# A rebuilt projection front for a hybrid Fourier and attention layer on eight cores: DFT by decimation, six PSUM banks, keys in units of four tiles

## The chip, the cores and the metric

The kernel runs on the 8 cores of one Trainium2 chip (trn2), with no exchange between them. The time is the device time of the slowest core, in microseconds. Engines are named as in the profile: PE (TensorE matmul), PEld (its weight load), DVE (VectorE), ACT (ScalarE), POOL (GpSimd), SP (SyncE, which issues the loads; its queue is SPq).

## What is computed

One layer over 2048 latent tokens and 256 context tokens, width 1024, in float32.

```python
h = rmsnorm(x, norm_g) * (1 + scale) + shift          # scale, shift, gate from silu(c) @ w_mod + b_mod
p = h @ w_in                                          # 512 q | 128 k | 128 v | 512 gate_a | 512 u | 512 gate_f
q, k = rope(rmsnorm_heads(p_q)), rope(rmsnorm_heads(p_k))     # 8 query heads, 2 key heads of 64
k, v = concat(k, k_ctx), concat(v, v_ctx)             # context: the same weights, own scale and shift
attn = softmax(q k^T / 8) v                           # 2304 keys
z = real(fft2(u, over 2048 positions and 128 channels of each of 4 groups)) @ w_f
y = concat(attn * silu(gate_a), z * silu(gate_f)) @ w_o
out = rmsnorm(x + gate * y, final_g)
```

## The kernel before

**Tiling.** Each core computes the keys and values of all 2304 tokens (18 tiles of 128, in nine pairs g = 0 to 8; pair 8 is the context), and the queries, gates, Fourier rows and output of its own 256 tokens. `project` is the front: everything up to the queries, keys, values, Fourier rows and gates. `attend` then runs four blocks of two heads over nine pairs of key tiles, and a last stage multiplies by w_o. Each engine has a hand-written instruction order; semaphores tie them together.

**Keys and values.** The transposed tokens xt arrive tile by tile (ring of six). ACT rounds one to xt_hi (`xt_high`, L402), POOL or DVE subtracts the rest (`xt_low`, L340 and L613), and PE runs 24 matmuls a tile on the pieces (`split_matmul`, L75 to L77). The result of pair g goes to PSUM bank g % 2. DVE's `evacuate` multiplies by each token's 1/rms and adds the bias (L650). ACT squares the keys, DVE sums them by head, POOL multiplies by the gain and takes the power -0.5 (`key_gain`, L350), DVE rotates (L679 to L664), ACT doubles, PE transposes (`key_transpose`, L902), and ACT and DVE split the result into high and low parts (`key_high` L438, `key_low` L692). A pair's key steps run two to four pairs behind its matmuls.

**1/rms of the tokens and the DFT.** The tokens also arrive by rows, in x_fold: five loads of 2 MB into the two buffers xf, tiles t = 0 to 3 with four quarters each, and t = 4 (named FT) with the core's own 256 tokens and the 256 of context. ACT squares them with a row sum (`squares`, L409), DVE and POOL make rstd. For the DFT over positions ACT scales two quarters (`fold_scale`), DVE adds them to the other two (`fold_pairs`, L626) and makes an even and an odd sum (`fold_sums`, L634, L635). PE then multiplies by cosine and sine tables: `dft`, 72 fp32 matmuls of 130 or 128 columns (L915 to L919), at four places between the key and value pairs.

**The rest of the front.** PE runs the context pair in fp32 (L886), transposes the own rows, and multiplies by w_q (`queries(0)` and `(1)`, L942); then 32 fp32 matmuls `fourier_in` (L968), eight `gate_rows` of 24 matmuls, `channel_mix` (L980), and, among them, 20 products for the row maxima of attention block 0 (L1117, reduced by DVE at L1124), which the first softmax needs. DVE accumulates the output gate from eight rows of w_mod (`gate_row`, L1084): three in the front and five in attention block 0.

**What sets the order around the change.** SP issues the loads in program order and stops at each wait: a later load can't pass one whose buffer is not free. ACT, DVE and POOL likewise run their lists in order; the change rewrites all five lists. The context weights (`context_weights`, L454) overwrite w_kv on ACT before pair 8.

## Time and profile before

| | us |
|---|---|
| median of 3 runs (lowest, highest) | 359.01 (358.45, 359.65) |
| the profiled execution | 356.53 |
| its span, core 5 (the slowest) | 354.5 |
| spans of cores 0 to 7 | 347.9, 341.0, 340.1, 347.6, 351.6, 354.5, 349.4, 344.8 |
| granted TensorE clock of cores 0 to 7 | .921 .940 .929 .926 .857 .857 .924 .925 |
| first key and value matmul, core 5 | 30.77 |
| last matmul of queries(1), core 5 | 156.60 |
| first attention score matmul (L1368), core 5 | 213.24 |
| busy in the span: PE, DVE, ACT, POOL | 302.8, 222.2, 150.0, 150.8 |

The front is the time to the first L1368; what follows is attention and output. Busy time is a sum over the span; a stretch is read from the windows, and who held whom from the timeline's bracket (idle time before the instruction, and its releaser).

### The profile page before, as it was taken

To read this page: it belongs to the slowest core of one execution; us is meant where nothing else is said; L and a number is where in the kernel's file an instruction comes from. 1 tells how busy PE (TensorE), PEld (TensorE's weight loads), DVE (VectorE), ACT (ScalarE), POOL (GpSimd) and SP (SyncE) were. 2 spreads that over 40 slices of the span, in tenths; PEclk is the share of its full clock that TensorE was granted. 3 is DMA by queue.
4 is the path that set the end of the run, shared out by engine and by line. 5 is a ranking of instruction groups with operands and counts; after the bars stand their busy time and mean duration, and the time that the engine had idled before them with its cause. 6 is when DMAs were issued, how large, how long until landed. Compare 5 with 4: busy or idle time off the path is not lost.

```text
span 354.5 us, 4208 instructions; the slowest of 8 cores (340.1 to 354.5 us)
## 1 busy us (share of the span) xinstructions
PE 302.8 (85%) x1581; PEld 213.1 (60%) x1581; DVE 222.2 (63%) x329; ACT 150.0 (42%) x240; POOL 150.8 (43%) x95
## 2 busy tenths in 40 slices
...
GB/s 159 305 337 344 327 321 343 329 322 193 32 319 36 320 149 258 39 12 107 2 172 292 248 2 146 362 25 2 329 86 233 6 0 0 0 2 0 0 0 118
DMA packets 12406, 55.60 MB, mean 157 GB/s; under 512 B 1083, under 2 KB 1507, under 8 KB 11236
## 3 DMA queue, kind: packets, MB, share of 16 engines
...
HBM read 54.30 MB, written 1.05 MB: 156 GB/s over the span
## 4 chain that ended last, share of the span: by engine, by line
PE 46%; DVE 21%; issue 10%; DMA 9%; ACT 6%; SPq 3%; POOL 3%; DVEq 0%; POOLq 0%; ACTq 0%
DMA xf<-in_x_fold 7%; PE bank_pair L1381 6%; PE bank_pair L1117 5%; PE bank_pair L942 5%; PE bank_pair L968 5%; DVE w_o_lo L1294 4%; PE bank_pair L1368 3%; PE bank_pair L75 3%; PE bank_pair L76 3%; PE bank_pair L77 3%; PE bank_pair L1369 3%; ACT square L409 2%; PE bank_pair L886 2%; DMA w_gate<-in_w_mod 2%; DVE gate_acc L1084 2%
## 5 line engine op out<-in xcount | busy, mean ns | idle before, releaser
L1124 DVE TENSOR_REDUCE chunk_max<-bank_pair 128x1 f32<-128x512 f32 (+1 forms) x80 | 48.6, 634 | 34.2 <-PE bank_pair L1117 33.4
L1179 POOL TENSOR_TENSOR prob_sum<-prob_sum,prob 128x1024 f32<-128x1024 f32 x20 | 53.2, 2661 | 23.2 <-DVE prob_sum L1179 21.0
L1224 ACT ACTIVATE prob<-bank_pair 128x1024 f32<-128x1024 f32 x36 | 36.8, 1026 | 59.9 <-PE bank_pair L1369 59.7
L75 PE MATMUL bank_pair<-w_kv_hi,xt_hi 128*128 128x256 f32 x128 | 38.6, 301 | 9.3 <-DVE w_kv_lo L606 6.5
L1381 PE MATMUL bank_pair<-prob,v 128*64 128x512 f32 x144 | 43.1, 679 | 0.0
L340 POOL TENSOR_TENSOR xt_lo<-xt,xt_hi 128x1024 fp32r<-128x1024 f32 x8 | 20.5, 2567 | 52.8 <-ACT xt_hi L402 52.8
L1117 PE MATMUL bank_pair<-keys,q_hilo 128*128 128x512 f32 (+1 forms) x80 | 36.8, 470 | 3.1 <-DVE chunk_max L1124 2.8
L76 PE MATMUL bank_pair<-w_kv_lo,xt_hi 128*128 128x256 f32 x128 | 37.7, 294 | 0.0
L77 PE MATMUL bank_pair<-w_kv_hi,xt_lo 128*128 128x256 f32 x128 | 37.5, 293 | 0.0
L359 POOL TENSOR_TENSOR w_lo<-w_raw,w_hi 128x1024 fp32r<-128x1024 f32 x8 | 18.9, 2371 | 38.7 <-ACT w_hi L483 38.7
L1368 PE MATMUL bank_pair<-q_hilo,keys 128*128 128x512 f32 x72 | 32.5, 452 | 0.0
L75 PEld LDWEIGHTS bank_pair<-w_kv_hi,xt_hi 128*128 128x128 f32 x128 | 26.1, 204 | 10.3 <-issue 10.3
L1117 PEld LDWEIGHTS bank_pair<-keys,q_hilo 128*128 128x128 f32 x80 | 17.1, 213 | 23.9 <-DVE chunk_max L1124 14.6
L1369 PE MATMUL bank_pair<-q_negm,keys 65*128 65x512 f32 x72 | 30.3, 420 | 0.0
L76 PEld LDWEIGHTS bank_pair<-w_kv_lo,xt_hi 128*128 128x128 f32 x128 | 26.2, 205 | 0.0
L77 PEld LDWEIGHTS bank_pair<-w_kv_hi,xt_lo 128*128 128x128 f32 x128 | 26.1, 204 | 0.0
L1368 PEld LDWEIGHTS bank_pair<-q_hilo,keys 128*128 128x128 f32 x72 | 15.0, 208 | 14.1 <-ACT prob L1224 6.0
L613 DVE TENSOR_TENSOR xt_lo<-xt,xt_hi 128x1024 fp32r<-128x1024 f32 x8 | 16.1, 2012 | 11.6 <-ACT xt_hi L402 11.6
L409 ACT ACTIVATE square<-xf 128x1024 bf16<-128x1024 f32 x20 | 20.9, 1046 | 5.7 <-DMA xf<-in_x_fold 5.7
L915 PE MATMUL bank_pair<-coef_c,xf 128*128 128x130 f32 x64 | 14.6, 314 | 7.1 <-DVE xf L635 7.1
L75 PE MATMUL bank_pair<-h_hi,w_hi 128*128 128x256 f32 x64 | 20.4, 319 | 0.0
L77 PE MATMUL bank_pair<-h_hi,w_lo 128*128 128x256 f32 x64 | 20.0, 313 | 0.0
...
## 6 DMA issues: line engine op xcount, KB each, us to landing
xf<-in_x_fold SPq DMA_DIRECT2D x5, 2048.0 KB, 14.8
...
```

The source lines that it names most:

```text
L75: pe.matmul(out, lhs_hi, rhs_hi, start=first, stop=False)
L76: pe.matmul(out, lhs_hi, rhs_lo, start=False, stop=False)
L77: return pe.matmul(out, lhs_lo, rhs_hi, start=False, stop=last)
L340: nc.gpsimd.tensor_tensor(k.xt_lo[i % XT_SLOTS][:], k.xt[i % XT_SLOTS][:], k.xt_hi[i % 4][:].bitcast(F32), ALU.subtract).then_inc(s.xt_lo_ ...
L409: nc.scalar.activation(k.square[a % 2][:], k.xf[t % 2][:, a, :], ACT.Square, accum_out=k.stat[:, t, a:a + 1]).then_inc(s.square, 1)
L1117: nc.tensor.matmul(max_bank(k, b, u)[:, 0:MAX_CHUNKS[kc]], block_queries(k.q_hilo, b)[:, qt * P:(qt + 1) * P], k.keys[:, 2 * b // (HQ // H ...
L1124: nc.vector.reduce_max(k.chunk_max[:, qt, kc:kc + 1], max_bank(k, b, u)[:, 0:MAX_CHUNKS[kc]], X_AXIS).then_inc(s.max_free, 1)
L1179: return tensor.tensor_tensor(k.prob_sum[:], before, k.prob[(b * PAIRS + n) % PROBS][:], ALU.add)
L1224: nc.scalar.activation(k.prob[J % PROBS][:], score_out(J)[:], ACT.Exp).then_inc(s.exp, 1)
L1368: nc.tensor.matmul(out, k.keys[:, kvh, 0, keys], block_queries(k.q_hilo, b), start=True, stop=False)
L1369: last = nc.tensor.matmul(out, k.keys[0:HD + 1, kvh, 1, keys], block_queries(k.q_negm, b)[0:HD + 1, :], start=False, stop=True)
L1381: last = nc.tensor.matmul(values_out(b)[e * HD:(e + 1) * HD, :], k.v[:, kvh, 2 * j + e, :], k.prob[J % PROBS][:, e * QB:(e + 1) * QB], sta ...
```

## The change

It rewrites the front. The main parts:

1. **DFT by decimation.** x_fold holds plain tiles of 128 tokens. After `fold_scale` and `fold_pairs`, the new `fold_add` on DVE accumulates the 8 folds, with one factor per core, into two parts of 128x1024: 2, 4, 4, 4 instructions for t = 0 to 3, replacing the 8 of `fold_sums`. PE does 16 fp32 matmuls of 258 columns late in the front, replacing the 72. Only 258 columns of coefficients are loaded.
2. **PSUM.** Key and value pairs use six banks (g % 6) instead of two; q_ps is banks 3 and 2. The context pair 8 has bank 2, so queries(1) waits for its evacuation.
3. **Keys in units** of four tiles (5 units, the order 0, 1, 2, FT, 3): one chain of key steps for each, over one set of buffers.
4. **Loads.** The four w_mod tiles of the scale go first, the row tiles come in the order 0, 1, FT, 2, 3 and each from the third on waits for `fold_add` (s.acc) or the transposes of the own rows.
5. **PE order.** Gate rows 0 to 5 come before the DFT, in the places between the last key units; `fourier_in` follows the DFT. `own_transpose` is ahead of the context pair, which now waits for all of h.
6. **Attention.** The five `gate_row` of block 0 move into the front; w_o_hi is loaded in four pieces; some PSUM pairs change names.

```diff
+KV_BANKS = 6
+ROW_ORDER = (0, 1, FT, 2, 3)
+KEY_ORDER = (0, 1, 2, FT, 3)
+XT_ON_DVE = (1, 3, 5, 7, 9, 13)
+EARLY_GATES = 6
-RING = 5
+RING = 4
-GATE_ROW_AT = {3: 0, 4: 1, 5: 2, 6: 7, 7: 8}
-    q_ps = bank[0:2]
+    q_ps = (bank[3], bank[2])
-        return bank[g % 2].rearrange("p (e n) -> p e n", e=2)
+        return bank[g % KV_BANKS].rearrange("p (e n) -> p e n", e=2)
...
     @block.sync
+        for j in range(4):
+            load_mod(j, 1)
+        sp.dma_start(k.w_kv[:], d["w_kv"]).then_inc(s.w_kv, 16)
+        load_xt(0)
+        load_xt(1)
...
+        load_xt(10)
+        load_xt(11)
+        sp.wait_ge(s.m, 2)
+        load_rows(1)
+        load_rope(0, ROPE_SPLIT, s.rope)
+        load_xt(12)
+        load_xt(13)
+        sp.wait_ge(s.acc, 2)
+        load_rows(2)
+        for i in range(14, KT):
             load_xt(i)
+        sp.wait_ge(s.acc, 6)
+        load_rows(3)
         load_rope(ROPE_SPLIT, KT, s.rope_late)
         sp.wait_ge(s.kv, CTX_G)
         sp.dma_start(k.w_q[:], d["w_query"]).then_inc(s.w_q, 16)
+        sp.wait_ge(s.x_tr, KD // 2)
+        load_rows(4)
...
     @block.vector
+        def fold_add(t):
+            x = rows_in(t)
+            for a in range(2):
+                fold = 2 * t + a
...
+                dve.wait_ge(s.fold_p, fold + 1)
+                for part in range(2):
...
+                    nc.vector.scalar_tensor_tensor(out, x[:, a, :], factor, before, ALU.mult, ALU.add).then_inc(s.acc, 1)
+        evacuate(2)
+        fold_pairs(2)
+        head_sums(2)
+        key_rotate(2)
+        fold_add(2)
+        evacuate(FT)
...
     @block.tensor
+            if g == CTX_G:
+                pe.wait_ge(s.w_ctx, 1)
+                pe.wait_ge(s.h, KD // 2)
...
+        def dft(c):
+            if c == 0:
+                pe.wait_ge(s.acc, 14)
...
+            for part in range(2):
+                last = nc.tensor.matmul(z_ps(c), k.folded[:, part, c * P:(c + 1) * P], k.coef[:, part, :], start=(part == 0),
+                                        stop=(part == 1))
...
         def queries(e):
             pe.wait_ge(s.h, KD // 2)
             pe.wait_ge(s.w_q, 16)
-            pe.wait_ge(s.evac, NG)
+            if e:
+                pe.wait_ge(s.evac, evacuated(FT))
...
+        keys_values(5)
+        keys_values(6)
+        key_transpose(0)
+        keys_values(7)
+        key_transpose(1)
+        for u in range(KD // 2):
+            own_transpose(u)
         keys_values(CTX_G)
         queries(0)
-        key_transpose(CTX_G - 1)
+        key_transpose(2)
         queries(1)
-        key_transpose(CTX_G)
+        key_transpose(FT)
+        gate_in(0)
         query_transpose(0)
         query_transpose(1)
+        gate_in(1)
+        gate_in(2)
+        key_transpose(3)
         query_transpose(2)
         query_transpose(3)
+        gate_in(3)
+        gate_in(4, range(0, 4))
+        gate_in(5, range(4, 8))
+        for c in range(KD):
+            dft(c)
+            if c % 2:
+                max_scores(nc, k, s, pe, 0, 8 + c // 2)
...
-                for c in range(3, KD):
-                    if b == 0 and j == GATE_ROW_AT[c]:
-                        gate_row(nc, k, s, dve, c)
```

**ACT ahead of token tiles 14 and 15.** Before, the two roundings xt_hi_79 and xt_hi_80 from xt_67 and xt_68 (tiles 14 and 15) stood behind pair steps and one `fold_scale`:

```order
L402 ACTIVATE xt_hi_77<-xt_65 128x1024
L429 ACTIVATE k_sq<-kv_86 128x256
L402 ACTIVATE xt_hi_78<-xt_66 128x1024
L438 ACTIVATE keys<-bank_pair 128x2x256
L416 ACTIVATE xf_59<-xf_59,rstd_sign 128x1024 x2
L434 ACTIVATE k_rot_94<-k_rot_94 128x4x64
L402 ACTIVATE xt_hi_79<-xt_67 128x1024
L429 ACTIVATE k_sq<-kv_87 128x256
L402 ACTIVATE xt_hi_80<-xt_68 128x1024
```

In the change, the same two come last here:

```order
L459 ACTIVATE xt_hi_78<-xt_66 128x1024
L474 ACTIVATE xf_60<-xf_60,rstd_sign 128x1024 x2
L486 ACTIVATE k_rot<-k_rot 128x8x64
L481 ACTIVATE k_sq<-kv 128x512
L467 ACTIVATE square_63,stat<-xf_59 128x1024
L467 ACTIVATE square_64,stat<-xf_59 128x1024
L467 ACTIVATE square_63,stat<-xf_59 128x1024
L467 ACTIVATE square_64,stat<-xf_59 128x1024
L506 ACTIVATE w_kv<-w_kv,scale 128x256 x8
L490 ACTIVATE keys<-bank_pair 128x2x512
L459 ACTIVATE xt_hi_79<-xt_67 128x1024
```

Four squares of the own and context rows (xf_59), the eight context weights and a `key_high` of 512 columns now stand ahead of them.

**DVE around the context evacuation.** Before, `evacuate` of pair 7 (first row), its head sums, a rotation and `key_low`:

```order
L650 SCALAR_TENSOR_TENSOR kv_86<-bank_pair,rstd,bias_bc 128x256 x2
L657 TENSOR_REDUCE hstat<-k_sq 128x4
L659 TENSOR_SCALAR hstat<-hstat 128x4
L679 TENSOR_TENSOR k_n<-k_g_90,hrstd 128x256
L683 TENSOR_TENSOR k_sin<-k_n,rope 128x256
L685 TENSOR_TENSOR k_n<-k_n,rope 128x256
L663 TENSOR_TENSOR k_rot_94<-k_n,k_sin 128x4x2x16
L664 TENSOR_TENSOR k_rot_94<-k_n,k_sin 128x4x2x16
L692 TENSOR_TENSOR keys<-bank_pair,keys 64x2x256
L675 TENSOR_TENSOR k_rot_93<-k_g_89,hrstd 128x4x64
L692 TENSOR_TENSOR keys<-bank_pair,keys 64x2x256
```

In the change, from `own_low` to `evacuate(FT)`, the last row, for which queries(1) on PE waits:

```order
L787 TENSOR_TENSOR h_lo<-h,h_hi 128x2048
L729 SCALAR_TENSOR_TENSOR kv<-bank_pair,rstd,bias_bc 128x256 x4
L696 SCALAR_TENSOR_TENSOR xf_60<-xf_60,rstd 128x1024 x2
L740 TENSOR_REDUCE hstat<-k_sq 128x8
L742 TENSOR_SCALAR hstat<-hstat 128x8
L764 TENSOR_TENSOR k_n<-k_g,hrstd 128x512
L768 TENSOR_TENSOR k_sin<-k_n,rope 128x512
L770 TENSOR_TENSOR k_n<-k_n,rope 128x512
L746 TENSOR_TENSOR k_rot<-k_n,k_sin 128x8x2x16
L747 TENSOR_TENSOR k_rot<-k_n,k_sin 128x8x2x16
L716 SCALAR_TENSOR_TENSOR folded<-xf_60,table,folded 128x1024 x4
L729 SCALAR_TENSOR_TENSOR kv<-bank_pair,rstd,bias_bc 128x256 x2
```

Four `fold_add` of 128x1024 (folded), and unit 2's whole rotation, stand ahead of it.

## Rows read from the trace of the kernel before

**Rows 1.** Windows, core 5: stretch, each engine's busy us (xcount), granted clock, DMA share, GB/s.
```profile
28.70:62.00 33.30, 30.73 (x277) 27.98 (x278) 15.68 (x19) 16.96 (x28) 9.09 (x5) 0.90 0.99 331
62.00:120.00 58.00, 43.24 (x327) 41.98 (x325) 44.96 (x80) 37.68 (x65) 34.95 (x31) 0.88 0.64 208
120.00:158.00 38.00, 34.60 (x137) 23.00 (x137) 22.79 (x49) 22.52 (x44) 12.52 (x11) 0.84 0.42 149
158.00:213.30 55.30, 53.14 (x307) 48.76 (x306) 31.28 (x44) 16.33 (x29) 19.73 (x10) 0.79 0.41 134
213.30:247.00 33.70, 33.09 (x115) 16.51 (x114) 26.38 (x30) 15.23 (x17) 20.09 (x8) 0.81 0.43 141
```

**Rows 2.** Timeline of PE: start us, us, what, idle before and its releaser.
```profile
30.77 0.55 PE L75 MATMUL bank_pair<-w_kv_hi,xt_hi 128*128 128x256 f32 x1 [6.49 <-DVE w_kv_lo L606]
...
73.07 0.69 PE L902 MATMUL bank_pair<-table,k_rot 128*128 128x128 f32 x2 [4.76 <-ACT k_rot L434]
...
89.36 0.80 PE L915 MATMUL bank_pair<-coef_c,xf 128*128 128x130 f32 x2 [5.51 <-DVE xf L635]
...
95.23 0.36 PE L75 MATMUL bank_pair<-w_kv_hi,xt_hi 128*128 128x256 f32 x1
...
101.06 0.60 PE L902 MATMUL bank_pair<-table,k_rot 128*128 128x128 f32 x4
...
109.02 0.38 PE L915 MATMUL bank_pair<-coef_c,xf 128*128 128x130 f32 x1 [1.62 <-DVE xf L635]
...
112.69 0.27 PE L902 MATMUL bank_pair<-table,k_rot 128*128 128x128 f32 x1
...
213.24 0.44 PE L1368 MATMUL bank_pair<-q_hilo,keys 128*128 128x512 f32 x1
```

**Rows 3.** The chain of waits, core 5: start us, us, what.
```profile
116.99 3.32 ACT w_kv L454 x8
120.35 7.74 PE bank_pair L886 x32
...
138.97 8.69 PE bank_pair L942 x16
...
169.01 1.06 PE bank_pair L968 x4
...
241.86 3.31 DVE gate_acc L1084
245.20 1.28 DVE gate_acc L1084
```

**Rows 4.** Groups by line and shape, 0 to 213.3 us, core 5.
```profile
L409 ACT ACTIVATE square<-xf 128x1024 bf16<-128x1024 f32 x20 | 20.9, 1046 | 5.7 <-DMA xf<-in_x_fold 5.7
L340 POOL TENSOR_TENSOR xt_lo<-xt,xt_hi 128x1024 fp32r<-128x1024 f32 x8 | 20.5, 2567 | 52.8 <-ACT xt_hi L402 52.8
...
L402 ACT ACTIVATE xt_hi<-xt 128x1024 fp32r<-128x1024 f32 x16 | 16.6, 1047 | 1.4 <-PE bank_pair L77 1.1 <-DMA xt<-in_x_t 0.2
...
L626 DVE SCALAR_TENSOR_TENSOR xf<-xf,rstd 128x1024 f32<-128x1024 f32 x8 | 9.9, 1276 | 0.0
...
L350 POOL TENSOR_TENSOR hrstd<-hstat,minus_half 128x4 f32<-128x4 f32 x9 | 12.7, 1409 | 3.8 <-DVE hstat L659 3.3
...
L650 DVE SCALAR_TENSOR_TENSOR kv<-bank_pair,rstd,bias_bc 128x256 f32<-128x256 f32 x14 | 6.1, 473 | 0.1
```

**Rows 5.** Timeline of VectorE and GpSimd at 162 us.
```profile
161.79 0.69 DVE L722 TENSOR_TENSOR q_sin<-q_n,rope 128x512 f32<-128x512 f32 x1
162.51 2.77 DVE L724 TENSOR_TENSOR q_n<-q_n,rope 128x512 f32<-128x512 f32 x1
...
162.38 2.35 POOL L359 TENSOR_TENSOR w_lo<-w_raw,w_hi 128x1024 fp32r<-128x1024 f32 x1 [1.84 <-ACT w_hi L483]
```

**Rows 6.** Timeline of SyncE's queue and ScalarE around the last row load.
```profile
112.89 0.33 SPq L255 DMA_DIRECT2D xf<-in_x_fold  x1
...
123.14 1.06 ACT L409 ACTIVATE square<-xf 128x1024 bf16<-128x1024 f32 x1 [2.06 <-DMA xf<-in_x_fold]
```

More of the change, by code:

```diff
@@ L793, in _ @@
-        evacuate(CTX_G)
-        head_sums(CTX_G)
-        key_rotate(CTX_G - 1)
-        key_low(CTX_G - 3)
-        key_rotate(CTX_G)
-        key_low(CTX_G - 2)
-        z_shift()
-        nc.vector.memset(k.keys[HD:HD + 1, :, 1, :].bitcast(F32), 1.0).then_inc(s.ones, 1)
-        key_low(CTX_G - 1)
+        xt_low(9)
+        token_mean(0)
+        evacuate(0)
+        fold_pairs(0)
+        head_sums(0)
+        fold_add(0)
+        token_mean(1)
+        key_rotate(0)
+        xt_low(13)
+        evacuate(1)
@@ L802, in _ @@
+        fold_pairs(1)
+        head_sums(1)
+        fold_add(1)
+        token_mean(FT)
+        key_rotate(1)
+        key_low(0)
+        token_mean(2)
+        key_low(1)
+        own_low()
+        evacuate(2)
[4 more added lines that the diff above has]
+        evacuate(FT)
+        head_sums(FT)
+        token_mean(3)
         query_sums(0)
+        key_low(2)
+        key_rotate(FT)
         query_rotate(0)
+        evacuate(3)
+        head_sums(3)
@@ L821, in _ @@
+        for u in range(12, MAX_USES):
             max_reduce(nc, k, s, dve, 0, u)
@@ L894, in key_transpose @@
-        def key_transpose(g):
-            pe.wait_ge(s.k_dup, g + 1)
-            if g == 0:
+                pe.wait_ge(s.h, KD // 2)
+                pe.wait_ge(s.xt[i % XT_SLOTS], 16 * (i // XT_SLOTS + 1))
+                for c in range(KD):
+                    last = nc.tensor.matmul(out, k.xt[i % XT_SLOTS][:, c, :], k.w_kv[:, c, :], start=(c == 0), stop=(c == KD - 1))
+                return last
+            if g == KV_BANKS - 1:
+                pe.wait_ge(s.m_c, 2)
+            elif g >= KV_BANKS:
+                pe.wait_ge(s.evac, g - KV_BANKS + 1)
```

880 lines of the change are left out of this document (432 added, 448 removed).

## The prediction

> **What bounds the kernel now.** I read the windows of core 5 first. From 28.7 us, just ahead of the first key and value matmul, to 213.3, where attention starts, PE is busy 30.73 + 43.24 + 34.60 + 53.14 = 161.7 of 184.6 us [rows 1]. That leaves 22.9 idle, 2.1 of them ahead of the first matmul at 30.77 [rows 2]: so 20.8 within the work. The stretches differ. In 62 to 120 PE idles 14.8 us while no other engine is busy more than 45 of 58: a chain of waits through ACT, DVE and POOL. From 158 on PE is busy 53.1 of 55.3: there only less PE work shortens anything. In attention block 0 it is busy 33.09 of 33.70 [rows 1].
>
> The timeline of PE then says who was late: it waited 6.49 for w_kv_lo at the start, 4.76 for a doubled key (ACT), 5.51 for the DFT's sums (DVE) [rows 2]. So the front's end is a sum: start of the key matmuls + PE's work + PE's waits = 30.8 + 161.7 + 20.8 = 213.3. I forecast the same three terms for the new order. The waits need a walk through the five lists, each instruction at its own duration from the trace, each queue strictly in order.
>
> **Start.** w_kv_lo is now made in pieces of two chunks and the scale's w_mod tiles load ahead of the small Fourier tensors, so the first matmul comes about two us earlier. Bounds: 0, and the 6.49 waited for w_kv_lo now [rows 2], since the weights' pieces still need ACT and DVE in turn. I take 2.1: start at 28.7.
>
> **PE's work.** The DFT loses its 72 matmuls. Tile 1's 16 ran from 109.02 to 112.69, 3.67 us, when PE was warm; tile 2's 16 took 5.5 after a long idle (89.36 to the next pair at 95.23, with four transposes) [rows 2]. 72 at 0.23 are 16.5; at the second rate 25. The new DFT is 16 fp32 matmuls of 258 columns, as wide as `fourier_in`'s, of which each is two records of the profile, four records in 1.06 [rows 3]: 16 x 0.53 = 8.5. I take -8.0 (bounds -16 and -7). The key pairs (5.83 each, 95.23 to 101.06 [rows 2]), the context pair (7.74), the queries (8.69 each) [rows 3], `fourier_in`, the gate rows, the transposes and the maxima stay as many. Work: 161.7 - 8.0 = 153.7.
>
> **PE's waits.** Pairs 0 to 5 run almost without a wait, since six banks let PE leave its results unread; pair 5 ends at about 75.5, where its counterpart before ended at 101.06 [rows 2]. But the other engines' lists are no faster, and what they deferred is now waited for:
>
> *Pair 6, 5.3 us.* Its xt_hi stands on ACT behind the four squares of row tile 1 (1.05 each [rows 4]). Those rows are the load behind some 19 MB: at 331 GB/s [rows 1] 58 us, with SP's stops about 69. The low part of tile 12 on POOL also stands behind unit 0's steps. Pair 6 runs 80.8 to 88.
>
> *Pair 7, 12.3 us.* This is the largest, and the order listings for ACT show it. SP can load the own and context rows only after `fold_add(0)`, which DVE reaches at about 79 (bias copied at 66, then `fold_scale`, four evacuations, two `fold_pairs` of 1.28, the sums, while POOL's 2.57 us subtractions [rows 4] hold DVE). A row load took from its issue at 112.89 to the first square at 123.14 with 2.06 of ACT idle before it: 10.25 [rows 6]. So the rows are there at 89. Then, all on ACT: four squares to 93, eight context weights of 3.32 together [rows 3] to 96.5, `key_high(0)` 1, xt_hi 1.05 to 98.5; then POOL 2.57 to 101 [rows 4]. PE idles 88.7 to 101, pair 7 ends at 108.5.
>
> *Context pair, 5.5 us.* It now waits for all of h: own rows scaled, transposed, eight pieces out on ACT, about 114. Then 7.7, and queries(0) 8.7 to 129.7.
>
> *key_transpose(2), 6.5 us.* Behind h on ACT: h_high 2, `key_high(1)` 1, four squares 4.2; on DVE: key_low, own_low, four evacuations of 0.47 [rows 4], two pairs 2.6, sums; POOL's power 1.41 [rows 4]; DVE's rotation, three operations of 128x512 at 0.69 [rows 5] and two halves, 3; double. It comes at about 136.
>
> *queries(1), 6.9 us.* Its bank is freed by `evacuate(FT)`, which stands behind four `fold_add` (the order listings for DVE): 4 x 1.28 = 5.1 by the nearest row, `fold_pairs` [rows 4], plus up to one POOL subtraction of 2.35. It starts at 144 and ends at 153.5, which is no more than 3 us ahead of before.
>
> *Gate rows 0 to 3, 15.7 us.* They stand among the last units' transposes and query transposes, with 2.7, 6.2, 3.5 and 3.3 waited: for query_double and the Silu on ACT, for w_lo on POOL behind `query_gain`, for `key_rotate(3)` on DVE. From gate row 4 on PE has all it needs and never waits.
>
> Sum: 5.3 + 12.3 + 5.5 + 6.5 + 6.9 + 15.7 = 52.2. The front ends at 28.7 + 153.7 + 52.2 = 234.6, against 213.24 [rows 2]: **+21.4**.
>
> **Contention.** Three of these waits contain a DVE operation beside a POOL one. The multiply of 162.51 took 2.77 where its twin just before took 0.69, and POOL's subtraction ran from 162.38 to 164.73 [rows 5]: it ended when POOL's did. The change puts 14 `fold_add` with two SBUF inputs beside POOL's subtractions. The Trainium skill, page "SBUF — State Buffer", section "Who interferes with whom", says that a VectorE instruction with two SBUF inputs and a GpSimd one that reads SBUF shut each other out for a whole instruction. By that rule the evacuation, with one SBUF input, would pass freely, and only fold_pairs, fold_add and own_low be held, which rows 5 agree with. If holding costs nothing here and a row load alone comes at 331 GB/s (2.1 MB in 6.3 instead of 10.25), the waits shrink: 3.5 less before 79, 4 less for the load, 2.3 at queries(1), and about 1 less for each of the others that hang on them: 41, a front end near 223.5.
>
> **Attention and the rest.** Block 0 loses five gate rows on DVE. It is PE-bound (0.6 idle in 33.7 [rows 1]), and of its DVE work two pieces, 3.31 and 1.28, stood on the chain at its end [rows 3]. Bounds 0 and -4.6; I take -1, as the PE share says. Moved into the front's end, these rows lie beside PE's 46 us without a wait; if that cover went, they would cost 8 us. w_o_hi in four pieces and the PSUM renames: nothing, hidden by three blocks of attention.
>
> **Total.** +21.4 - 1 = +20.4, on the profiled 356.5: 377. The median of the three runs lies 2.5 above the profiled execution, so the same sum from it gives 379.5; I stay with 377, because the contention bound pulls down.
>
> **Rivals.**
> *The waits stay as they were* (faster). The mechanism: six banks and units decouple PE, and each late piece overlaps another; then waits are 20.8 as before, the end is 28.7 + 153.7 + 20.8 = 203.2, 10 less, and with block 0's 1 the time is 345.5 to 350; I say 348. For it: the pairs' early end at 75.5, 25 us ahead. Against: ACT's list puts the squares and context weights ahead of tile 14, and nothing can pass them. It decides where the waits sum to less than 31: above that the new front is later.
> *Held little, loads fast*: 223.5 - 213.2 - 1 = +9.3, 366.
> *The clock.* The granted clock was 0.79 in the dense stretch 158 to 213.3 and 0.90 in 28.7 to 62 [rows 1]. If the waits let more of PE's work run at the higher grant, the last 85 us of matmuls shorten by a tenth: 377 - 8 = 369. The skill's page "TensorE: Matmul & The Clock Gate", Part 1, says that a whole die is held at 13/16 of its clock once three of its cores run dense matmuls; by it, cores that wait at different moments would be held less, and the time would be the 369 worked out here.
> *Nothing changes*, the waits just eating the gain: 31 us of waits, 356 to 359.
>
> **Chances.** Forecast 0.53, little held 0.15, clock 0.11, faster 0.18, no difference 0.03 (within 0.3%, what a measurement here can tell from none). So faster 0.18, same 0.03, slower 0.79. The range takes in the forecast, the two milder cases, and above the forecast a third of its waits' uncertainty (each of nine waits may be 1 us longer): 361 to 387. The faster case is left out.
>
> **What would show it.** Right: in the changed profile pair 5 ends near 75; a PE wait of over 8 us ahead of pair 7, released through xt_lo and behind the context weights on ACT; a wait at queries(1) released by DVE's kv; last DFT-related matmuls in one block of 8.5 us; PE waits of 45 to 55 us between 28 and 235. Wrong: if the PE waits sum to under 31, or the rows for FT are issued well ahead of 79, the forecast falls; if they sum to 50 and the front still ends by 225, a work term was mis-sized.

## The result, and the profile after

The changed kernel takes 376.79 us (median of 4 runs, 376.32 to 377.55), the kernel before beside it 358.73 (4 runs, 358.21 to 359.65): a ratio of 1.0518, 95% interval 1.0484 to 1.0553. The forecast was 377.0. The profiled execution took 376.32; its span is 374.4 us, on core 1. The other spans were 373.4, 373.7, 373.6, 363.2, 362.9, 373.6 and 373.4 us.

Cores 4 and 5 are 11 us shorter, at a mean granted clock of 0.915 to 0.919; the other six are at 0.858 to 0.866. In the front, core 5's waits are as long as core 1's (49.6 and 48.0 us) and its PE work is 10.3 us less (150.1 for 160.5). Both kernels show both kinds of cores, so all comparisons below are between cores of the same kind; the profile of before showed core 5, a core of the slower kind, and core 1 here is one too.

The page's busy times and clock strip, beside those of before in the table ahead of the prediction:

```profile
PE 295.2 (79%) x1469; PEld 205.5 (55%) x1469; DVE 222.8 (59%) x294; ACT 147.3 (39%) x224; POOL 166.4 (44%) x89
...
PEclk9999999968598856756678888888899999999997
```

PE is busy 7.6 us less than before and the span is 19.9 longer: the kernel got slower with less work on its busiest engine. (Only 1.2 of the 7.6 are in the stretch from the first key matmul to attention, 160.5 for 161.7.)

The windows of core 1, from its first key and value matmul to attention. Columns: stretch, busy time of PE, PEld, DVE, ACT, POOL, granted clock, DMA share, GB/s.

```profile
27.76:60.00 32.24, 32.24 (x281) 28.82 (x282) 10.89 (x16) 11.33 (x14) 12.61 (x4) 1.00 1.01 331
60.00:120.00 60.00, 41.16 (x261) 38.35 (x260) 36.49 (x40) 41.80 (x69) 34.77 (x18) 0.82 0.70 235
120.00:158.00 38.00, 23.71 (x71) 12.63 (x69) 28.73 (x40) 16.32 (x25) 18.85 (x15) 0.70 0.27 92
158.00:200.00 42.00, 28.32 (x163) 26.71 (x162) 25.30 (x32) 13.54 (x25) 20.52 (x10) 0.66 0.29 90
200.00:236.23 36.23, 35.02 (x168) 30.26 (x166) 20.55 (x34) 7.30 (x15) 4.67 (x2) 0.81 0.37 115
```

Up to 236.23 PE is busy 32.24 + 41.16 + 23.71 + 28.32 + 35.02 = 160.5 of 208.5 us, so it waits 48.0; before it waited 20.8 [rows 1]. The waits lie in 60 to 120 (18.8), 120 to 158 (14.3) and 158 to 200 (13.7). Which matmuls waited is in the timeline of PE on core 1; the bracket has the wait and who ended it:

```profile
27.76 0.55 PE L81 MATMUL bank_pair<-w_kv_hi,xt_hi 128*128 128x256 f32 x1 [6.12 <-DVE w_kv_lo L676]
...
79.38 0.55 PE L81 MATMUL bank_pair<-w_kv_hi,xt_hi 128*128 128x256 f32 x1 [5.19 <-POOL xt_lo L388]
...
97.86 0.55 PE L81 MATMUL bank_pair<-w_kv_hi,xt_hi 128*128 128x256 f32 x1 [9.88 <-POOL xt_lo L388]
...
108.97 0.30 PE L1025 MATMUL bank_pair<-table,xf 128*128 128x128 f32 x1 [0.76 <-ACT h L522]
...
111.67 0.45 PE L967 MATMUL bank_pair<-w_kv,xt 128*128 128x256 f32 x1 [1.16 <-issue]
...
134.70 0.48 PE L998 MATMUL bank_pair<-table,k_rot 128*128 128x128 f32 x1 [6.81 <-ACT k_rot L486]
...
141.78 1.19 PE L1035 MATMUL bank_pair<-w_q,h 128*128 128x512 f32 x1 [5.11 <-DVE kv L729]
...
157.69 0.35 PE L1047 MATMUL bank_pair<-table,q_rot 128*128 128x128 f32 x1 [2.37 <-ACT q_rot L546]
...
168.24 0.55 PE L81 MATMUL bank_pair<-h_hi,w_hi 128*128 128x256 f32 x1 [8.98 <-issue]
...
174.34 0.39 PE L81 MATMUL bank_pair<-h_hi,w_hi 128*128 128x256 f32 x1 [1.21 <-ACT gates L561]
...
183.38 0.55 PE L81 MATMUL bank_pair<-h_hi,w_hi 128*128 128x256 f32 x1 [3.48 <-issue]
...
236.23 0.44 PE L1449 MATMUL bank_pair<-q_hilo,keys 128*128 128x512 f32 x1
```

First the start (27.76, before 30.77 [rows 2]); then pair 6, pair 7, the own transposes, the context pair, unit 2's transposes, queries(1), the query transposes, gate rows 1, 2 and 3. The last row is the first attention score matmul, 236.23, before 213.24 [rows 2].

What held pair 7 can be read backwards through three queues: SP's load of the own and context rows, POOL, and ACT.

```profile
75.11 0.33 SPq L299 DMA_DIRECT2D xf<-in_x_fold  x1
...
65.22 5.73 POOL L388 TENSOR_TENSOR xt_lo<-xt,xt_hi 128x1024 fp32r<-128x1024 f32 x2 [0.15 <-ACT xt_hi L459]
70.91 2.29 POOL L397 TENSOR_TENSOR k_g<-kv,head_bc 128x512 f32<-128x512 f32 x1
73.31 2.62 POOL L399 TENSOR_TENSOR hrstd<-hstat,minus_half 128x8 f32<-128x8 f32 x1
75.89 0.61 POOL L402 COPY v<-kv 128x512 f32<-128x512 f32 x1
76.45 2.78 POOL L388 TENSOR_TENSOR xt_lo<-xt,xt_hi 128x1024 fp32r<-128x1024 f32 x1
79.20 1.45 POOL L380 TENSOR_TENSOR rstd<-stat_eps,minus_half 128x4 f32<-128x4 f32 x1
80.73 0.30 POOL L383 TENSOR_TENSOR rstd_sign<-rstd,table 128x2 f32<-128x2 f32 x1
...
81.06 1.15 ACT L474 ACTIVATE xf<-xf,rstd_sign 128x1024 f32<-128x1024 f32 x1 [5.99 <-POOL rstd_sign L383]
...
84.58 1.04 ACT L467 ACTIVATE square<-xf 128x1024 bf16<-128x1024 f32 x1
```

The own and context rows were issued at 75.11 and were there when ACT came to them: the square at 84.58 has no wait. ACT had waited 5.99 us ahead of that for `rstd_sign` of row tile 1, which POOL made at 80.73, behind two subtractions in 5.73, unit 0's three steps and one more subtraction. Then came ACT's list as forecast: four squares, eight context weights, `key_high(0)`, tile 14.

Where POOL and DVE meet, DVE's and POOL's rows:

```profile
95.54 2.46 DVE L746 TENSOR_TENSOR k_rot<-k_n,k_sin 128x256 f32<-128x256 f32 x1
97.92 2.59 DVE L747 TENSOR_TENSOR k_rot<-k_n,k_sin 128x256 f32<-128x256 f32 x1
...
133.90 6.95 DVE L716 SCALAR_TENSOR_TENSOR folded<-xf,table,folded 128x1024 f32<-128x1024 f32 x4
140.78 0.86 DVE L729 SCALAR_TENSOR_TENSOR kv<-bank_pair,rstd,bias_bc 128x256 f32<-128x256 f32 x2
...
94.90 5.33 POOL L388 TENSOR_TENSOR xt_lo<-xt,xt_hi 128x1024 fp32r<-128x1024 f32 x2
...
118.92 4.04 POOL L380 TENSOR_TENSOR rstd<-stat_eps,minus_half 128x4 f32<-128x4 f32 x1 [14.65 <-DVE stat_eps L688]
```

The two halves of a rotation take 0.42 us each elsewhere and here 2.46 and 2.59, beside POOL's two subtractions of 94.90 to 100.23. Four `fold_add` take 6.95, where the forecast had 5.1 and up to 2.35 more for a POOL subtraction beside them, and queries(1) began right behind the evacuation of 140.78. The power of 128x4 elements on POOL took 4.04 beside DVE's `key_low` and `own_low` (1.0 to 1.5 elsewhere).

### The profile page after: what moved, and what is told of

Same layout as the page of the kernel before. It is cut to its first block, busy times and chain, and to the rows that moved or that the text cites. A ratio compares the mean times of both kernels' runs of the same rounds, so it can differ in the third digit from the quotient of the medians.

```text
span 374.4 us, 3900 instructions; the slowest of 8 cores (362.9 to 374.4 us)
## 1 busy us (share of the span) xinstructions
PE 295.2 (79%) x1469; PEld 205.5 (55%) x1469; DVE 222.8 (59%) x294; ACT 147.3 (39%) x224; POOL 166.4 (44%) x89
## 4 chain that ended last, share of the span: by engine, by line
PE 47%; DVE 23%; issue 10%; POOL 7%; ACT 6%; DMA 5%; SPq 1%; DVEq 0%; POOLq 0%; ACTq 0%
PE bank_pair L81 6%; PE bank_pair L1462 6%; PE bank_pair L82 6%; PE bank_pair L83 6%; PE bank_pair L1197 5%; DMA xt<-in_x_t 5%; PE bank_pair L1059 5%; DVE w_o_lo L1378 4%; PE bank_pair L1449 3%; DVE xf L696 3%; POOL hrstd L399 3%; PE bank_pair L1450 3%; PE bank_pair L1012 2%; ACT square L467 2%; DVE prob_sum L1259 2%
## 5 line engine op out<-in xcount | busy, mean ns | idle before, releaser
L1259 POOL TENSOR_TENSOR prob_sum<-prob_sum,prob 128x1024 f32<-128x1024 f32 x20 | 51.6, 2579 | 21.1 <-DVE prob_sum L1259 19.3
L81 PE MATMUL bank_pair<-w_kv_hi,xt_hi 128*128 128x256 f32 x128 | 40.5, 317 | 22.8 <-POOL xt_lo L388 16.6
L388 POOL TENSOR_TENSOR xt_lo<-xt,xt_hi 128x1024 fp32r<-128x1024 f32 x10 | 28.8, 2888 | 40.6 <-ACT xt_hi L459 40.6
L81 PEld LDWEIGHTS bank_pair<-w_kv_hi,xt_hi 128*128 128x128 f32 x128 | 27.6, 216 | 24.9 <-issue 18.4
L1462 PE MATMUL bank_pair<-prob,v 128*64 128x512 f32 x144 | 41.1, 650 | 0.0
L83 PE MATMUL bank_pair<-w_kv_hi,xt_lo 128*128 128x256 f32 x128 | 38.9, 304 | 0.0
L81 PE MATMUL bank_pair<-h_hi,w_hi 128*128 128x256 f32 x64 | 21.7, 340 | 13.7 <-issue 12.5
L82 PEld LDWEIGHTS bank_pair<-w_kv_lo,xt_hi 128*128 128x128 f32 x128 | 27.6, 215 | 0.3 <-issue 0.2
L1197 PEld LDWEIGHTS bank_pair<-keys,q_hilo 128*128 128x128 f32 x80 | 16.5, 206 | 19.7 <-DVE chunk_max L1204 13.8
L81 PEld LDWEIGHTS bank_pair<-h_hi,w_hi 128*128 128x128 f32 x64 | 15.7, 245 | 14.5 <-issue 14.5
L467 ACT ACTIVATE square<-xf 128x1024 bf16<-128x1024 f32 x20 | 20.8, 1044 | 4.4 <-DMA xf<-in_x_fold 4.4
L1035 PE MATMUL bank_pair<-w_q,h 128*128 128x512 f32 x32 | 18.4, 740 | 5.1 <-DVE kv L729 5.1
L82 PE MATMUL bank_pair<-h_lo,w_hi 128*128 128x256 f32 x64 | 21.1, 330 | 0.0
## 6 DMA issues: line engine op xcount, KB each, us to landing
w_o_hi<-in_w_o POOLq DMA_DIRECT2D x4, 1024.0 KB, 17.1
```

What stands on the lines that cost most here:

```text
L81: pe.matmul(out, lhs_hi, rhs_hi, start=first, stop=False)
L82: pe.matmul(out, lhs_hi, rhs_lo, start=False, stop=False)
L83: return pe.matmul(out, lhs_lo, rhs_hi, start=False, stop=last)
L388: nc.gpsimd.tensor_tensor(k.xt_lo[i % XT_SLOTS][:], k.xt[i % XT_SLOTS][:], k.xt_hi[i % 4][:].bitcast(F32), ALU.subtract).then_inc(s.xt_lo_ ...
L467: nc.scalar.activation(k.square[a % 2][:], rows_in(t)[:, a, :], ACT.Square, accum_out=k.stat[:, t, a:a + 1]).then_inc(s.square, 1)
L1197: nc.tensor.matmul(max_bank(k, b, u)[:, 0:MAX_CHUNKS[kc]], block_queries(k.q_hilo, b)[:, qt * P:(qt + 1) * P], k.keys[:, 2 * b // (HQ // H ...
```

## The experiments

Theories: **A**, the order of the lists makes PE wait, and moving steps gets the time back. **B**, the chains of ACT, DVE and POOL are the bound, and a wait that is removed comes back later. **C**, the clock. **D**, DVE and POOL hold each other. No experiment adds or leaves out work unless it says so.

Two first forms have no time, as their orders can't run. e1 is the form before e1b: POOL would have written to `keys` while its power ahead of that could still be running. In e2, the form before e2b, `fold_add(2)` stood just ahead of `fold_add(3)`: SP waits for it before it loads the weights of gate row 2, ACT waits for these, and the steps that DVE does first hang on ACT.

All in one table. The last two columns are medians of core spans: of the cores with a mean granted clock over 0.895, and of those under it, with the number of readings.

| kernel | median us (runs) | cores over 0.895 | cores under |
|---|---|---|---|
| before, beside them, five sets of 7 runs | 355.8 to 359.5 | 341.7 to 343.3 | 353.5 to 356.3 |
| changed kernel | 376.8 (4; spans of 6) | 362.6 (8) | 373.8 (40) |
| e4, weights of gate row 1 early | 378.6 (6) | 365.3 (12) | 376.0 (36) |
| e6, folds on 8 columns | 367.7 (6) | 352.8 (20) | 364.9 (28) |
| e1b, tiles 14 and 15 early | 370.8 (4) | 358.5 (24) | 369.5 (8) |
| e2b, fold_add(2) later | 374.1 (4) | 360.2 (2) | 371.0 (30) |
| e5, own chain early | 376.6 (6) | 362.6 (36) | 373.5 (12) |
| e7, e5 and e2b | 374.1 (5) | 359.8 (24) | 371.5 (16) |
| e8, e5 and tile 13 early | 377.1 (5) | 362.3 (22) | 374.8 (18) |
| e9, e4 and row_out early | 375.0 (6) | 360.0 (10) | 372.2 (38) |
| e10, all orders | 370.1 (5) | 354.4 (28) | 367.5 (12) |
| e11, low parts on DVE | 374.3 (4) | 361.0 (26) | 373.6 (6) |
| e12, e10 and e11 | 367.5 (5) | 352.2 (28) | 364.2 (12) |
| e13, e12 and rows early | 346.9 (4) | 344.3 (32) | none |

### The DFT's work on DVE (e6)

e6 leaves out most of DVE's work for the DFT, so its output is wrong and only its time is of use.

```diff
-                nc.vector.scalar_tensor_tensor(x[:, a, :], x[:, a, :], k.rstd[:, t, a:a + 1], x[:, 2 + a, :], ALU.mult,
+                nc.vector.scalar_tensor_tensor(x[:, a, 0:8], x[:, a, 0:8], k.rstd[:, t, a:a + 1], x[:, 2 + a, 0:8], ALU.mult,
...
-                    out = k.folded[:, part, :]
+                    out = k.folded[:, part, 0:8]
```

> The changed kernel with fold_pairs and fold_add on 8 of 1024 columns: nearly all of DVE's work for the DFT (33 us in the trace, with its holding of POOL) is left out; loads, scales and the DFT's matmuls stay. Theory A: these instructions stand in the chains ahead of pair 6 (POOL's subtractions held 5.7 us for two), pair 7, key_transpose(2) and queries(1); the front ends 12 to 18 us earlier, about 362. If the port between DVE and POOL matters, POOL's power instructions beside them (4.0 and 4.4 us now, 1.0 elsewhere) take 1.0 to 1.6 each. Theory B: the same sign, over 20 us. If the DFT's DVE work is not in the chains at all, less than 4 us.

Measured: 9.8 us less on the cores over 0.895, 8.9 on the others. The sign and place are A's, the size is below its 12 to 18: the 9.9 us ahead of pair 7 stayed at 9.9 (everything before it moved 3 us forward), queries(1) lost its wait, unit 2's fell from 6.8 to 4.8. So an amount like half of the loss hangs on this work. That is not half of what the change did: DVE is busy 122.0 us in the front with the change, 112.9 before and 96.2 here, so e6 takes away 26 us, of which the change had added 9. POOL's power for row tile 2 still took 4.04 us, beside `key_low` and `own_low`, which were not cut; so its length doesn't come from the folds, and the expectation of 1.0 was wrong there.

### One step out of its place at a time (e1b, e2b, e4, e9)

```diff
+        load_xt(14)
+        load_xt(15)
         sp.wait_ge(s.acc, 2)
         load_rows(2)
...
         xt_high(13)
+        xt_high(14)
+        xt_high(15)
         fold_scale(1)
...
         token_rstd(1)
+        xt_low(14)
+        xt_low(15)
         key_unit(1)
         token_rstd(FT)
```

> The changed kernel with token tiles 14 and 15 loaded ahead of the own and context rows, rounded on ACT right after tiles 12 and 13, and subtracted on POOL ahead of unit 1's key steps. Theory A (the lists' order makes PE wait): the 9.9 us ahead of pair 7 fall to under 1, pair 7 ends near 94 instead of 106, and, as ACT is 2 us sooner at the own rows, the context pair starts 5 to 8 us earlier; the time falls by 4 to 8, to about 371. Theory B (ACT, DVE and POOL are the bound as engines, so the wait only moves): the wait comes back ahead of the own transposes or the context pair and the time falls by less than 2 us. Theory C (the clock): no change beyond 1 us, with a lower granted clock where the wait was.

Measured: 4.1 and 4.3 us less. PE's waits in it, for pair 6 and for unit 1:

```profile
81.08 0.55 PE L81 MATMUL bank_pair<-w_kv_hi,xt_hi 128*128 128x256 f32 x1 [4.14 <-POOL xt_lo L390]
...
102.20 0.48 PE L1001 MATMUL bank_pair<-table,k_rot 128*128 128x128 f32 x1 [5.96 <-ACT k_rot L489]
```

The wait ahead of pair 7 is gone (1.03 is left inside pair 6, for tile 13), and 6.0 us of a new wait stand ahead of unit 1's transposes. The time is at the low end of A's 4 to 8, and B's "less than 2" missed; but what B said of the waits holds for the larger part of the 9.9. The context pair starts at 109.4 in place of 111.7.

e2b moves four DVE instructions:

```diff
         key_rotate(2)
-        fold_add(2)
         evacuate(FT)
         head_sums(FT)
+        fold_add(2)
```

> The changed kernel with the four DVE instructions of fold_add(2) (6.95 us in its trace) moved from ahead of the context evacuation to just behind its head sums. Theory A: the 5.1 us wait ahead of queries(1) falls to under 1, and the front gains 2 to 5 us, as key_rotate(FT) and the query sums on DVE still stand behind fold_add(2). Theory B: it comes back in full at gate rows 1 to 3, and the gain is under 1 us.

Measured: 2.4 (two readings only) to 2.8 less, the low end of A: the wait of queries(1) is gone, 1.4 us of it stand at the next transposes.

```diff
         query_gain(0)
+        weight_low(1)
         key_unit(3)
         query_gain(1)
-        weight_low(1)
         weight_low(2)
...
         key_high(2)
+        weight_high(1)
         key_double(FT)
         fold_scale(3)
         key_high(FT)
         key_squares(3)
-        weight_high(1)
         query_double(0)
```

> The changed kernel with the high and low parts of gate row 1's weights made before unit 3's key steps (ACT after key_high(2), POOL after query_gain(0)). Theory A: gate row 1 no longer waits 9.0 us for POOL and starts near 160; gate row 2 then still waits for w_lo(2), which POOL makes at about 166 to 168 as now, so the front gains 3 to 6 us: about 372. Theory B: unit 3's steps are pushed back by POOL's 2.4 us and the gain is 0 to 2 us.

Measured: 2.2 to 2.7 us **more**; neither theory had a loss. Gate row 1 no longer waits, and gate row 2 waits this long for ACT's reading of gate row 0:

```profile
175.56 0.55 PE L81 MATMUL bank_pair<-h_hi,w_hi 128*128 128x256 f32 x1 [10.70 <-ACT gates L561]
```

That reading stands behind `query_double(1)`, at the end of unit 3's and the second query tile's chain on DVE. By the lists this chain is now longer by POOL's subtraction ahead of `key_unit(3)` and by ACT's rounding ahead of `key_double(FT)`; no run parts the two. e9 takes the reading out of that place:

```diff
         weight_high(2)
+        row_out(0)
         key_double(3)
         query_high(0)
         query_high(1)
+        row_out(1)
         query_double(1)
-        row_out(0)
-        row_out(1)
```

> e4 gained nothing although gate row 1 no longer waited: gate row 2 then waited 10.7 us for ACT's reading of gate row 0 (row_out(0)), which stands behind query_double(1). Here, on top of e4, row_out(0) and row_out(1) stand ahead of it. Theory A: the waits at gate rows 1 and 2 (9.0 and 1.2 in the changed kernel) both fall under 2, but gate row 3 waits for DVE's and ACT's last query steps, 3.5 now and then up to 8; gain 3 to 7 us. Theory B (the chain through key_rotate(3) and query_rotate(1) on DVE is the bound): the same sum of waits stands at gate row 3, gain under 1 us.

Measured against e4: 5.3 and 3.8 us less; against the changed kernel 2.6 and 1.6. The two waits are 5.7 (gate row 2, for its weights) and 4.1 (gate row 3) where there were 9.0, 1.2 and 3.5. The range for A began at 3.

### The whole middle reordered (e5, e7, e8)

e5 adds to e1b: tiles 12 and 13 ahead of row tile 1's squares, tile 12's subtraction ahead of unit 0, `key_rotate(1)` ahead of `fold_add(1)`, and the own rows scaled ahead of the context weights. The lines below show POOL's and DVE's part.

```diff
-        key_unit(0)
         xt_low(12)
+        key_unit(0)
         token_rstd(1)
...
-        fold_add(1)
         token_mean(FT)
         key_rotate(1)
         key_low(0)
+        fold_add(1)
```

> As e1b, and also: tiles 12 and 13 rounded ahead of row tile 1's squares and subtracted ahead of unit 0 on POOL; the own rows' mean, unit 1's rotation and key_low(0) ahead of fold_add(1) on DVE; own rows scaled ahead of the context weights on ACT. No instruction is added or left out, only order. Theory A: the waits ahead of pairs 6 and 7 (5.2 and 9.9 us) both fall under 1.5, the context pair starts near 100 instead of 111.7, and the time falls by 8 to 12 us, to 365 to 369. Theory B: less than 4 us, since DVE and POOL are busy 37 and 35 us of the 60 there and hold each other.

Measured: 0.0 and 0.3 less than the changed kernel, and 4 more than e1b, which it contains. A's forecast failed. The trace has two places, the second half of pair 6 and queries(0):

```profile
89.47 0.55 PE L81 MATMUL bank_pair<-w_kv_hi,xt_hi 128*128 128x256 f32 x1 [10.02 <-DVE xt_lo L686]
...
126.00 1.19 PE L1038 MATMUL bank_pair<-w_q,h 128*128 128x512 f32 x1 [7.75 <-DMA w_q<-in_w_query]
```

Tile 13's low part stands on DVE behind `key_rotate(0)`, and that waits for POOL's unit 0, which e5 pushed back by one subtraction. With 1.1 ahead of it and nothing at pair 7, the two pairs wait 11.1 us in place of 15.1. The second place takes this back: w_q stands in SP's list behind row tile 2, and that load waits for `fold_add(1)`, which e5 itself put behind a rotation. Row tile 2 was issued at 106.12 (93.41 in the changed kernel) and w_q at 106.97, no sooner than in the changed kernel (106.49) though pair 7 was done earlier; beside row tile 2 it took 18.9 us to land, against 9.8.

> e5 and e2b together. Theory A: their gains add up, 10 to 16 us, to 361 to 367. Theory B: no more than the larger of the two.

e7, with e2b's step as well, gave 2.8 and 2.0 us over e5: e2b's gain is the same in either kernel (2.4 and 2.8). The expected 10 to 16 rested on e5's gain, which was not there; queries(0) still waited 6.3 for w_q.

e8 takes tile 13 out of that place (and loads w_q ahead of row tile 2):

```diff
         head_sums(0)
+        xt_low(13)
         fold_add(0)
         token_mean(1)
         key_rotate(0)
-        xt_low(13)
```

> e5 gained nothing: its pair 7's tile... pair 6's second half waited 10.0 us for DVE's xt_lo of tile 13, which stands behind key_rotate(0), and that waited for POOL's unit 0, which e5 had put behind tile 12. Here that subtraction stands ahead of fold_add(0), and w_q is loaded ahead of row tile 2. Theory A: pairs 6 and 7 run without a wait over 2 us, pair 7 ends near 88, and the time is 5 to 10 us under e5's, 4 to 10 under the changed kernel's. Theory B (the waits only move): a wait of 8 us or more stands ahead of unit 1's transposes, and the time is within 3 us of e5's.

Measured: 0.3 less and 1.3 more than e5, so nothing. Pairs 6 and 7 run as expected, pair 7 ends near 88, and PE waits for unit 0's transposes instead:

```profile
88.73 0.48 PE L1001 MATMUL bank_pair<-table,k_rot 128*128 128x128 f32 x1 [7.14 <-ACT k_rot L489]
...
82.92 2.62 DVE L749 TENSOR_TENSOR k_rot<-k_n,k_sin 128x256 f32<-128x256 f32 x1
85.46 2.56 DVE L750 TENSOR_TENSOR k_rot<-k_n,k_sin 128x256 f32<-128x256 f32 x1
...
82.89 4.84 POOL L390 TENSOR_TENSOR xt_lo<-xt,xt_hi 128x1024 fp32r<-128x1024 f32 x2
```

This is B in the time and in what it says of the waits, though not at the place it named (8 us or more at unit 1): with the pairs out of the way, PE waits 7.1 for unit 0, 5.7 for unit 1 and 11.4 for unit 2. Within it is D: the rotation's two halves are 2.6 us each beside POOL's two subtractions. And the 11.4 is in part e8's own doing: row tile 2, now behind w_q and `fold_add(1)`, is issued at 104.81, and ACT waits 3.96 us for it ahead of its squares.

### Port or order (e11)

```diff
-XT_ON_DVE = (1, 3, 5, 7, 9, 13)
+XT_ON_DVE = (1, 3, 5, 7, 9, 10, 11, 12, 13, 14, 15)
```

with the five subtractions taken out of POOL's list and put into DVE's.

> The changed kernel with the five subtractions of tiles 10, 11, 12, 14 and 15 moved from POOL (2.4 to 2.9 us each) to DVE (1.22 each when it is alone): 6.1 us of work more on DVE. Theory D (a POOL instruction that reads SBUF holds DVE's two-input instructions): fold_pairs(0) falls from 4.8 to 2.5 us, key_rotate(0)'s 2.71 to 0.69, key_rotate(1)'s halves from 2.46 and 2.59 to 0.42, so DVE is done no later in spite of the added work, rstd(1) comes from POOL about 8 us earlier, the waits ahead of pairs 6 and 7 (5.2 and 9.9) fall to under 2 and about 6, and the time falls by 3 to 8 us to 369 to 374. Theory A alone (order, the port costs nothing): DVE's added 6.1 us delay units 0 and 1, and the time rises by 0 to 4.

Measured: 1.6 and 0.2 us less. Durations, from DVE, ACT and PE:

```profile
71.99 2.47 DVE L691 SCALAR_TENSOR_TENSOR xf<-xf,rstd 128x1024 f32<-128x1024 f32 x2
...
102.97 0.42 DVE L741 TENSOR_TENSOR k_rot<-k_n,k_sin 128x256 f32<-128x256 f32 x1
103.31 0.42 DVE L742 TENSOR_TENSOR k_rot<-k_n,k_sin 128x256 f32<-128x256 f32 x1
...
89.19 1.06 ACT L462 ACTIVATE square<-xf 128x1024 bf16<-128x1024 f32 x1 [3.95 <-DMA xf<-in_x_fold]
...
99.89 0.55 PE L81 MATMUL bank_pair<-w_kv_hi,xt_hi 128*128 128x256 f32 x1 [14.04 <-DVE xt_lo L678]
```

The durations that D named came as it had them: both `fold_pairs(0)` 2.47 (4.82 in the changed kernel), the halves 0.42 (2.46, 2.59), and DVE ended `fold_add(1)` at 93.6 (93.3) though it had done three more subtractions by then. The Trainium skill, page "SBUF — State Buffer", section "Who interferes with whom", has it that a VectorE instruction with two SBUF inputs and a GpSimd one reading SBUF lock each other out; these rows agree. The time did not follow D's 3 to 8: the row load became the last thing to wait for, 3.95 us on ACT, and pair 7 waited 14.0 in place of 9.9. Pair 6 waited 0.9 in place of 5.2, so the two still wait 15 us together. A row load that holds ACT ahead of tile 14 is the mechanism that the prediction had put at pair 7; it was hidden behind POOL until POOL was free.

### Everything together, and the row buffers (e10, e12, e13)

> All order changes together: e8, e2b, e9, and own_low behind unit 2's rotation on DVE (POOL's power for row tile 2 took 4.0 us beside it, 1.0 elsewhere). Theory A: gains add up to 12 to 20 us; time near 360, which is level with the kernel before. To beat that kernel it would have to reach 355 on the slower cores. Theory B: at most 6 us, 371.

e10 is 8.2 and 6.3 us under the changed kernel: about B's 6, half of A's 12 to 20.

> e10 with all low parts from tile 10 on DVE. In e8 the halves of key_rotate(0) took 2.62 and 2.56 us beside POOL's subtractions of tiles 14 and 15, and PE waited 7.1 for unit 0 and 5.7 for unit 1. Theory D: both waits fall by 4 us or more, the context pair starts near 103 instead of 112, and the time falls by 4 to 9 us below e10's, to 361 to 366 on the slower cores. Theory A alone: no change or up to 4 us more.

e12 is 2.2 and 3.3 under e10, below D's 4 to 9; the waits for units 0 and 1 fell together by 3.2 us (4.5 to 1.8, 6.4 to 5.9 in the timelines). ACT now waited for both row loads (0.3 and 2.7 us), and PE waited 8.8 us for unit 2. Row tile 2 was issued at 106.7 in e10 and at 102.6 in e12, against 93.4 in the changed kernel: the reorderings had put `fold_add(1)`, for which its buffer waits, further back.

e13 gives the own and context rows buffers of their own, so that row tile 2 loads into the first row buffer after `fold_add(0)`, moves unit 2's steps ahead, and puts `context_weights` on ACT behind `key_double(1)` and the late `rope` load ahead of w_q:

```diff
+    fixed("own_rows", "own", 4096, [P, OT, D])
+    fixed("ctx_rows", "keys", 28672, [P, OT, D])
...
     def rows_in(t):
-        return k.xf[ROW_ORDER.index(t) % 2]
+        return k.own_rows if t == FT else k.xf[t % 2]
...
+        sp.wait_ge(s.mod_row, 2)
+        load_rows(FT)
         sp.wait_ge(s.acc, 2)
         load_rows(2)
...
-        h_high()
-        key_high(1)
         squares(2)
-        fold_scale(2)
+        key_high(1)
         key_squares(2)
+        fold_scale(2)
+        h_high()
...
         key_rotate(2)
-        own_low()
         evacuate(FT)
         head_sums(FT)
+        own_low()
         fold_add(2)
```

> e12, in which the row loads are now late (ACT waits for them at the own rows and 2.7 us at row tile 2, and unit 2's transposes are waited for 8.8 us). Here the own and context rows get buffers of their own (12 KB region own, and a part of keys that is not yet written), so row tile 2 loads into xf[0] after fold_add(0) instead of after fold_add(1), about 20 us earlier, and its squares, evacuation and rotation move ahead of fold_add(2) and own_low. If the row buffers are what holds the front now: the wait ahead of unit 2's transposes falls from 8.8 to under 2, the later waits keep their sum (20 us), and the time falls 5 to 9 us below e12's, to 357 to 361, level with the kernel before. If the chain of DVE and POOL steps for each unit is the bound, under 3 us.

Measured: 346.9 us (346.5 to 347.3), 7.9 under e12 on cores of the same clock. Row tile 2 was issued at 76.2. Its squares on ACT and unit 2's transposes on PE, neither with a wait:

```profile
103.52 1.05 ACT L477 ACTIVATE square<-xf 128x1024 bf16<-128x1024 f32 x1
...
119.76 0.33 PE L1013 MATMUL bank_pair<-table,k_rot 128*128 128x128 f32 x1
```

The window of its core 3 from the first matmul to attention, and the same for the changed kernel on core 5 and the kernel before on core 1, all three over 0.895:

```profile
29.42:211.02 181.60, 151.05 (x934) 131.44 (x935) 119.52 (x165) 90.07 (x144) 76.60 (x42) 0.90 0.61 197
```

```profile
29.05:228.81 199.76, 150.12 (x934) 129.27 (x935) 121.99 (x160) 90.19 (x144) 91.43 (x47) 0.86 0.55 181
```

```profile
30.73:205.62 174.89, 149.99 (x1042) 132.80 (x1043) 112.75 (x187) 90.52 (x158) 77.81 (x56) 0.94 0.60 200
```

PE's work is 151.1, 150.1 and 150.0 us; its waits are 30.6, 49.6 and 24.9. These three rows are the case in short. e13 is nearly level with the kernel before, 344.3 against 342.3 as medians of core spans; its front still ends 5.4 us later (211.0 against 205.6). By its slowest core it is somewhat better, as its cores differ less: 346.9 against 347.9, 351.7 and 351.8, the three runs of before beside it in which every core was at 0.92 or over. In none of e13's four runs was a core under 0.9, in four of before's seven two or more were; whether that is e13's doing was not tested. Which part of e13 counts, the buffers or the moved steps, was not tested either.

## Why the prediction was right, and where it was not

By the forecast's three terms, on core 1: the start came at 27.8 (28.7 forecast), PE's work was 160.5 (153.7), its waits 48.0 (52.2), the front ended at 236.2 (234.6). That the sum came within 2 us is luck: two errors of 4 to 7 us had opposite signs.

- **The waits as the cause: right.** The front's loss is theirs, on cores of either clock (before to after: 20.8 to 48.0, and 24.9 to 49.6). The faster rival needed them under 31; the e13 order reaches 30.6 and comes within 2 us in the time, near where the prediction put the border.
- **PE's work: mis-sized by 6.8, and by two larger errors inside it.** PE's busy time from the first key matmul to attention, by what it ran (each moment counted once):

| us | before, core 5 | changed, core 1 | before, core 1 | changed, core 5 | e13, core 3 |
|---|---|---|---|---|---|
| granted clock of the stretch | 0.85 | 0.79 | 0.94 | 0.86 | 0.90 |
| DFT | 19.7 | 8.5 | 20.2 | 7.0 | 7.0 |
| key pairs 0 to 7 | 50.0 | 53.8 | 50.2 | 53.9 | 51.5 |
| gate rows | 26.7 | 29.9 | 22.9 | 27.3 | 30.6 |
| queries | 17.1 | 18.2 | 14.0 | 16.5 | 13.7 |
| channel product (4 matmuls) | 0 | 1.7 | 0 | 1.7 | 1.7 |
| all PE work | 161.7 | 160.5 | 150.0 | 150.1 | 151.1 |

  The DFT saved 11.2, more than the 8.0 taken and within its bounds. But the step "stay as many", which left the rest of the work as long as before, failed by 10. A part of 1.7 is work that moved: the channel product ran from 6.9 us on in the kernel before, ahead of the first key matmul, and now from 35.5 us on, among the key pairs. The rest is the same matmuls taking longer, and the granted clock shows how. Around pair 7, on core 1:

```profile
88.30:97.80 9.50, 0.00 (x0) 0.00 (x0) 9.40 (x9) 8.72 (x15) 8.23 (x5) 0.60 0.40 138
97.90:102.90 5.00, 5.00 (x23) 5.00 (x24) 3.74 (x3) 0.63 (x1) 4.88 (x2) 0.50 0.82 302
104.00:106.30 2.30, 2.30 (x22) 2.30 (x20) 0.00 (x0) 0.00 (x0) 0.28 (x1) 1.00 0.00 0
```

  Nothing ran from 88.3 to 97.8; then PE ran at a granted clock of 0.50, the lower of its two levels (1.2 GHz), and by 104.0 at the full one. The pair took 8.6 us, against 5.83 [rows 2]; pair 6 took 7.7, gate row 1 took 4.9, gate row 2 3.5. So a wait can cost more than its own length, here some 8 us on top of 48. It depends on where the waits lie and not on their sum: e13 has 19 us fewer of them and as much PE work, as its gate rows, between waits of 6.4, 3.3, 4.9 and 4.1 us, take longer than in the changed kernel.
- **Pair 6: 5.2 (5.3 forecast).** e5 takes the two steps named out of the way, POOL's unit 0 and ACT's squares, and the wait ahead of the pair is 1.1 (its second half then waits 10.0, for another step).
- **Pair 7: 9.9 (12.3), by another releaser.** The step that failed was the load of the own and context rows "only after `fold_add(0)`, which DVE reaches at about 79", with the rows there at 89: the load went at 75.1, and nobody waited for it at 84.6. ACT was held by POOL's rstd of row tile 1. The second half of the step, ACT's list ahead of tile 14, held; and e11 shows that the load was next in line.
- **Context pair: 0.8 + 1.2 (5.5).** h's chain ran beside pair 7, which itself was slower than assumed.
- **Unit 2: 6.8 (6.5). queries(1): 5.1 (6.9).** Both near the forecast; e2b removed the second by the step named.
- **Gate rows and query transposes: 16.0 (15.7).** Their sum was right, the parts were not: 2.4, 9.0, 1.2, 3.5 for 2.7, 6.2, 3.5, 3.3. e4 shows why such parts can't be costed one by one: it removed one wait and lost 2.5 us.
- **Contention: there, and not free.** e11's durations show it. But freeing POOL of the subtractions was worth 1.6 us or less, and the rival "held little", at 366, was 11 under the forecast.
- **Clock rival: wrong.** It wanted a higher grant where PE waits. In 120 to 158 and 158 to 200 the granted clock was 0.70 and 0.66, against 0.84 and 0.79 before, and the dense stretch behind was at 0.81 on core 1 and 1.00 on core 5, about what each kind of core had in its dense stretch before. These are cores 5 and 6 in that stretch, two cores of one die (cores 4 to 7):

```profile
200.00:236.23 36.23, 34.33 (x183) 28.43 (x182) 24.37 (x39) 11.06 (x18) 11.62 (x8) 1.00 0.46 139
...
200.00:236.23 36.23, 35.01 (x167) 30.28 (x166) 20.83 (x33) 7.92 (x16) 5.45 (x3) 0.81 0.32 97
```

  The Trainium skill, page "TensorE: Matmul & The Clock Gate", Part 1, gives 13/16 of the clock for a whole die while three of its cores run dense matmuls. The size agrees, 0.81; the reach does not. Here it goes by pairs of cores: in 101 executions on record, of all kernels of this case, cores 0 and 1, 2 and 3, 4 and 5, 6 and 7 were always both over a mean clock of 0.895 or both under it, while the two pairs of a die differed in 76 of 202 cases. What decides which pair is held was not tested.
- **Attention: -3.1 (-1).** Span less front is 138.2 for 141.3. From the front's end to the first product of block 0's query sums (L1473, before L1392) it was 43.1 for 44.1, as forecast; the rest came later and was not looked into.
